# Early expert tiles of a PEER layer: stores from another queue, fetches behind the low halves, one wait ahead of all three passes

### What does this kernel compute?

```python
q = (xt @ w_q).reshape(T, PEER_HEADS, 2, PEER_HALF)
s = jnp.einsum('thpc,hpnc->thpn', q, sub_keys)
...
best_s, pos = lax.top_k(cand_s, PEER_TOPK)
idx = jnp.take_along_axis(cand_i, pos, axis=-1)
gate = jax.nn.softmax(best_s.astype(jnp.float32), axis=-1).astype(xn.dtype)
...
act = jax.nn.gelu(jnp.einsum('tkd,td->tk', u_tab[ib], xb), approximate=False)
return jnp.einsum('tk,tkd->td', act * gb, v_tab[ib])
```

### What was edited?

Three things in `routing`. The store of each gelu tile is issued by SyncE instead of ScalarE; SyncE's order becomes, for each tile n, the load of tile n+6 and then the store of tile n (before, the load of tile n+4 stood at that place). GpSimd makes the low halves of a batch ahead of the row fetches of that batch, and the first batch fetches two rows instead of four. On TensorE the wait for the low half stands ahead of the first pass, and the three passes are interleaved by slice. No arithmetic is added or removed.

```diff
+                def store_gelu(n):
+                    banks.wait_taken(sp, ("up", n))
+                    sp.dma_start(gelus[n], ge[:, n % 2, 0:TU]).then_inc(nxt.ge_out[n % 2], 16)
+
...
-                for n in range(2, FIRST + NU):
+                def tile(n):
+                    if n + 6 < EARLY + NU:
+                        load_u(n + 6)
+                    store_gelu(n)
+
+                for n in range(2, 6):
                     load_u(n)
+                for n in range(FIRST):
+                    tile(n)
                 for n in range(NB_):
                     for t in ups_of[n]:
-                        load_u(t + NU)
+                        tile(t)
                     if n % 2:
                         store_gates(n)
...
-                for n in range(EARLY - LAST + NU, EARLY + NU):
-                    load_u(n)
+                for n in range(EARLY - LAST, EARLY):
+                    tile(n)
...
                 for n in range(LATE):
-                    for k in range(fetched, min(NS, fetched + (DOTS if n else 2 * DOTS))):
+                    for t in ups_of[n]:
+                        pool_low(t)
+                    for k in range(fetched, min(NS, fetched + DOTS)):
                         up_rows.fetch(pool, k)
                         fetched += 1
-                    for t in ups_of[n]:
-                        pool_low(t)
...
                 def up(n):
                     g = ("up", n)
                     banks.wait_free(pe, g)
-                    pe.wait_ge(u_hi, n + 1)
+                    wait_low(pe, n)
                     q, out = n % 2, banks.bank(g)[:, 0:TU]
                     for k in range(KD):
                         w = slice(k * P, (k + 1) * P)
                         nc.tensor.matmul(out, uh[:, q, w], m.xh[:, k, P + NS:], start=(k == 0), stop=False)
                         nc.tensor.matmul(out, uh[:, q, w], m.xl[:, k, P + NS:], start=False, stop=False)
-                    wait_low(pe, n)
-                    for k in range(KD):
-                        w = slice(k * P, (k + 1) * P)
                         t = nc.tensor.matmul(out, ul[:, q, w], m.xh[:, k, P + NS:], start=False, stop=(k == KD - 1))
                     t.then_inc(done, 1)
...
                     nc.scalar.activation(ge[:, n % 2, 0:TU], banks.bank(("up", n))[:, 0:TU],
                                          ACT.Gelu).then_inc(banks.taken["act"], 1)
-                    banks.wait_taken(act, ("up", n))
-                    act.dma_start(gelus[n], ge[:, n % 2, 0:TU]).then_inc(nxt.ge_out[n % 2], 16)
```

### What does the profiler show before the change?

One profiled execution on the slowest core, in us unless ns is written; L12 is line 12 of the kernel. 1 busy time (PEld: TensorE's weight loads), 2 busy tenths in 40 slices (PEclk: granted clock), 3 DMA queues, 4 the chain that ended last, 5 costly groups with the idle time before them and its releaser, 6 DMA issues.

```text
span 1530.3 us, 25321 instructions
## 1 busy us (share of the span) xinstructions
PE 1451.6 (95%) x9438; PEld 1311.3 (86%) x9438; DVE 1275.8 (83%) x2444; ACT 829.3 (54%) x1571; POOL 504.4 (33%) x425
## 2 busy tenths in 40 slices
PE   7999699999999999999998989999989999999999
PEld 6898578779999999998998979999868888888887
DVE  4538778675799899999868949999979999998996
ACT  4453454133244667777767754444546565655653
POOL 4111620010177867776731103222212222221210
PEclk9999999999999999999999999999999999999999
DMA  5230001321266898999999999999999999999993
GB/s 185 93 98 1 8 30 61 135 97 70 75 192 231 283 321 301 346 340 311 334 353 386 384 350 352 380 380 324 386 408 410 410 409 411 409 411 409 410 390 105
DMA packets 168440, 420.49 MB, mean 275 GB/s; under 512 B 12897, under 2 KB 100097, under 8 KB 151681
## 3 DMA queue, kind: packets, MB, share of 16 engines
q1 hardware_dynamic: 125632, 234.06, 42.3%
q0 software_dynamic: 27712, 167.82, 28.3%
q10 hardware_dynamic: 14976, 17.05, 3.1%
HBM read 372.44 MB, written 46.40 MB: 274 GB/s over the span
## 4 chain that ended last, share of the span: by engine, by line
PE 47%; DVE 15%; DMA 6%; POOL 2%; issue 1%; ACT 1%; SPq 0%; ACTq 0%; DVEq 0%; POOLq 0%
PE bank L2426 7%; PE bank L2428 7%; PE bank L2427 7%; PE banks L2426 3%; PE banks L2428 3%; PE banks L2427 3%; PE bank L2102 3%; PE bank L2097 3%; PE bank L2098 3%; DVE pair_rows L1885 2%; DMA u_raw<-in_peer_u 2%; DVE onehot_i L2238 2%; DVE onehot_j L2238 2%; PE bank L2414 2%; PE bank L2415 2%; PE bank L2416 2%
## 5 line engine op out<-in xcount | busy, mean ns | idle before, releaser
L2097 PE MATMUL bank<-x_hi,u_split 128*128 128x320 f32 x832 | 253.4, 316 | 1.6 <-ACT u_split L2157 1.6
L2098 PE MATMUL bank<-x_lo,u_split 128*128 128x320 f32 x832 | 246.8, 309 | 0.0
L1804 POOL DMA_INDIRECT scores<-in_peer_uv,pair_index x86 | 106.3, 1236 | 389.0 <-DVE pair_sum L1828 387.9
L2473 ACT ACTIVATE act_tile<-onehots 128x384 f32<-128x384 f32 x128 | 124.3, 971 | 82.1 <-DVE act_lo L2515 78.4
L2097 PEld LDWEIGHTS bank<-x_hi,u_split 128*128 128x128 f32 x832 | 157.9, 190 | 2.6 <-issue 2.6
L2098 PEld LDWEIGHTS bank<-x_lo,u_split 128*128 128x128 f32 x832 | 157.2, 189 | 0.0
L2102 PE MATMUL bank<-x_hi,u_split 128*128 128x320 f32 x832 | 142.1, 312 | 13.2 <-POOL u_split L2008 13.2
L2102 PEld LDWEIGHTS bank<-x_hi,u_split 128*128 128x128 f32 x832 | 128.1, 190 | 15.3 <-POOL u_split L2008 15.3
L2008 POOL TENSOR_TENSOR u_split<-u_raw,u_split 128x1024 fp32r<-128x1024 f32 x41 | 98.8, 2412 | 79.9 <-DVE u_split L2008 58.2
L2426 PE MATMUL bank<-v_hi,act_hi 128*128 128x512 f32 x304 | 119.5, 393 | 1.5 <-DVE v_lo L2502 1.4
L2428 PE MATMUL bank<-v_hi,act_lo 128*128 128x512 f32 x304 | 119.1, 392 | 0.0
(11 more groups left out here) (433 smaller groups left out, 4055.7 us busy)
## 6 DMA issues: line engine op xcount, KB each, us to landing
v_raw<-in_peer_v SPq DMA_DIRECT2D x128, 512.0 KB, 10.8
u_raw<-in_peer_u SPq DMA_DIRECT2D x64, 512.0 KB, 7.1
u_raw_more<-in_peer_u SPq DMA_DIRECT2D x64, 512.0 KB, 7.1
gates<-gate_stage SPq DMA_DIRECT2D x24, 1024.0 KB, 7.4
onehots<-gates SPq DMA_DIRECT2D x32, 768.0 KB, 11.4
early_gelus<-early_gelu ACTq DMA_DIRECT2D x104, 160.0 KB, 5.4
gelu_tile<-early_gelus SPq DMA_DIRECT2D x104, 160.0 KB, 11.2
w_raw<-in_w_in SPq DMA_DIRECT2D x9, 1024.0 KB, 5.2
```

What stands on the lines that cost most here:

```text
L1804: pool.indirect_dma_start(self.slot(k), None, self.table, bass.IndirectOffsetOnAxis(ap=self.sidx[:, k:k + 1], axis=0)).then_inc(self.lande ...
L2097: nc.tensor.matmul(out, uh[:, q, w], m.xh[:, k, P + NS:], start=(k == 0), stop=False)
L2098: nc.tensor.matmul(out, uh[:, q, w], m.xl[:, k, P + NS:], start=False, stop=False)
L2473: nc.scalar.activation(af[n % 2][:], gt[:, it % 2, :, jj], ACT.Copy).then_inc(gate_cols, 1)
```

### How fast was the old version?

| | |
|---|---|
| time, median of 3 runs | 1533.91 us (1532.0 to 1535.83) |
| profiled execution, its own time | 1532.0 us |
| its span in the profile | 1530.3 us |
| TensorE matmul busy (PE) | 1451.6 us, 95% of the span |
| VectorE busy (DVE) | 1275.8 us, 83% |
| ScalarE busy (ACT) | 829.3 us, 54% |
| GpSimd busy (POOL) | 504.4 us, 33% |
| tiles and gate batches in `routing` | from 410 to 903 us of the span |
| landing of a gelu store of 160 KB (median) | 5.4 us |
| landing of a u tile of 512 KB (median) | 7.1 us |

### Did it help?

New time over old: 1.034, so slower.

The changed kernel takes 1587.51 us (median of 4 runs, 1579.07 to 1590.8) against 1534.15 us before (the median of the three runs above and a fourth): a ratio of 1.034, with a 95% interval of 1.0297 to 1.0384. It is slower by 53 us; its profiled span is 1586.6 us against 1530.3.

The account below looks back on a forecast made before the run. The prediction took TensorE as nearly full from 410 to 903 us, with VectorE nearly as full. Opening 4, late first dots 10 and loop 22, less gains of 13, made about +23 us: 1,557 us, range 1,534 to 1,582.

Parts of the forecast that it names:

- The opening tiles: First 27 expert tiles on TensorE: low halves late for the first pass, 0.1 to 0.2 us a tile, +3 to 5 us.
- Late rows: GpSimd's row fetches lose their lead of four, delaying VectorE's dots; entered the sum as 10 plus 22 us.
- the late first dots: First batch on VectorE: first two fetches stand behind two more low halves, so dots come 7 to 13 us later.
- the loop's term: Later batches: about 20 us round four tiles, 5.1 a tile against 4.55; +14 to 31 us over 56 tiles.
- The row by which the lead of before was judged: First batch, kernel before: VectorE waited for a fetch landing at 513.91 us, even with four rows fetched ahead.
- the forecast turn: Each batch: low, two fetches landing in 7.2 us, dots, one-hots, gate products, next split; about 20 us.
- The gains: TensorE's 13.2 us of low-half waits and ScalarE's 24.0 us of weight-tile waits shrink, returning 10 to 15 us.
- The rival: Rows still land before VectorE needs them, only the gains remain: 1,515 us; faster was given 0.14.
- The stores "may cost a few": Gelu stores on SyncE's queue, behind loads and a later low half, may cost a few us; no term in the sum.

### Why was the prediction right in its direction and wrong in its size?

The forecast was 1,557 us, 23 us slower, in a range that ended at 1,582. The kernel took 1587.51 us, 53 us slower.

**The main cause.** The row fetches lost two rows of lead, one batch of eight tokens, and with that they became part of a closed loop through GpSimd, the transfer, VectorE and ScalarE. The new fetch order alone (low halves ahead of the fetches, two rows fewer), in the kernel before, took 1590.23 us, a ratio of 1.0378 (1.0343 to 1.0413), with 82.1 us of VectorE waiting for rows. With two more rows fetched in the first batch, and all else the same, it took 1537.9 us, a ratio of 1.0034 (1.0016 to 1.0053), with 23.0 us. The short lead is thus needed for the loss; whether it would cost as much with the fetches ahead of the low halves was not run. In the changed kernel VectorE waits 71.6 us for rows, and the stretch from the first gate product to the last dot takes 297.4 us instead of 239.4.

**The opening tiles: right in kind, priced low.** The prediction said that a low half which was in time for the third pass would be late for the first, and that the 27 opening tiles would lose 3 to 5 us. Its own rows gave less: 3.69 us until the low half and 3.52 us of one tile make 7.2 us for two tiles, not 7.4, so 0.1 us a tile. The first gate product, which stands behind the opening, came 5.4 us later (515.1 to 520.5 us), and 6.9 us later counted from each kernel's first tile (410.4 and 408.9 us). With TensorE's order of before put back into the changed kernel it came at 513.6 us, which puts this loss down to the single wait ahead of all three passes.

**Late rows: the right mechanism, mis-sized; this step failed.** The prediction put the late first dots at 7 to 13 us and the loop behind them at 14 to 31 us, about 32 us as the two terms entered the sum. The new fetch order alone cost 57 us. In the changed kernel the first dots of the first batch came 15.4 us later (512.23 to 527.65), and with the new fetch order alone 5.5 us later. The row by which the lead of before was judged had been waited for only 0.47 us; the longer wait, 4.94 us, was for the row ahead of it. The larger miss is the loop's term: it stood in the sum with 22 us, and from the first dots to the last dot 290.2 us passed instead of 242.3, 47.9 us more. These are 51 tiles (29 batches, two tiles each, one in every fourth): 5.7 us a tile against 4.75, where 5.1 against 4.55 had been assumed; no row shown gives the 4.55.

One turn of the loop runs from a row's fetch to its dot, to the one-hot that VectorE makes behind it, to ScalarE's gating and split, and to GpSimd's low half and the fetch behind that, two batches later. The forecast length of a turn, about 20 us, was right: two batches took 20.0 us on average. What it had wrong is how many tiles a turn holds. It counted four, but as every fourth batch has only one tile, two batches hold 3.5 on average, and 20.0 us for 3.5 tiles are the 5.7 us measured. The landing of the rows wasn't the cause: its median is 6.8 us in the changed kernel, where 7.2 had been assumed.

```profile
pair_rows<-in_peer_uv,up_index POOLq DMA_INDIRECT x64, 6.8
```

The same count says why two more rows help: a turn then goes round three batches, 5.25 tiles on average, and 20 us for these would be 3.8 us a tile (an estimate), less than the 4.75 that a tile took before, so that the loop would no longer set the pace.

The way round was not quite the forecast one either. The prediction went from the one-hots over TensorE's gate product to the next split, and left out that ScalarE splits the next tile behind its gating, and that the gating itself waits for VectorE's one-hot. In the turn that was traced a row took 9.65 us from issue to dot, ScalarE was idle for 4.96 us until the one-hot was there, gated at 668.51 us and split at 669.69. GpSimd's next low half began at 670.81, after 5.56 us of idle time, and the next fetches came behind it. So there the loop closes through ScalarE without waiting for a tile of TensorE, and that the forecast turn had the right length is partly luck. The Trainium skill (PSUM — Partial Sum Buffer, section Engine vs sequencer instructions) says that "ScalarE/VectorE/GpSimdE queues are strict FIFO"; the trace agrees, with the split right behind the gating.

**The gains: partly there, but not added to the sum as supposed.** Thirteen microseconds were taken off for TensorE's shorter waits and for earlier loads of weight tiles. TensorE's waits for low halves did shrink, from 13.2 to 7.3 us, and ScalarE's 24.0 us of waits for u tiles are gone. But TensorE's waits ahead of the gate products grew from 12.9 to 58.0 us, and the stretch from the last dot to the load of the next stage's gates gave back only 4.7 us. ScalarE waited for its stores instead: 52.0 us, 41.1 of them in that stretch, and 4.7 before. What the new order of loads and stores brought shows only where the rows are late: with ScalarE's stores and SyncE's old order put back into the changed kernel it took 1596.65 us, 9 us more, a ratio of 1.0424 (1.0376 to 1.0472) beside 1.034 (1.0297 to 1.0384), so that the two intervals just touch. The rival, that rows still land in time and the gains are left alone, did not occur; its 1,515 us was also 19 us below the kernel before, more than the 10 to 15 us put on the gains.

**The stores "may cost a few": too small, and dependent on the rest.** In the kernel before, the stores alone took 1545.66 us, a ratio of 1.0105 (1.0059 to 1.015), with 110.2 us of ScalarE waiting for them. The store of tile n stands in SyncE's order behind a load that waits for the low half of tile n+2, so it starts late, and ScalarE needs its buffer again at tile n+2.

**The parts do not add.** With GpSimd's fetch order of before put back, the changed kernel still took 1564.29 us, 31 us above the kernel before; nearly half of that lies ahead of the first gate product (14.9 us), where the stores alone lost nothing (514.1 us instead of 515.1). TensorE's single wait was not run alone, so its share of the rest stays open. In the whole change these costs are largely hidden, probably since VectorE's late rows hold the same engines up: the whole change (1587.51 us) is no slower than its fetch order alone (1590.23 us).

### What carries over to other kernels?

A gather's lead is not only a matter of its latency. Once the fetch stands behind work that depends on what the gathered rows release, the lead has to cover the whole loop, on every in-order queue that it passes. Trace that loop engine by engine, with each queue's order, and count how many tiles a turn really holds before costing it: here a turn of 20 us round four tiles would have cost some 13 us over 51 tiles (5.0 us a tile against 4.75, an estimate), and round 3.5 tiles it cost 47.9 us. And two rows fetched once, in the first batch, were worth 52 us here (1590.23 to 1537.9 us), so the prologue of such a pipeline is read before its steady state.

### What did the runs show of the hardware?

The late rows cost TensorE some of its clock as well. The changed kernel from 668 to 690 us (busy us and instructions of PE, PEld, DVE, ACT and POOL, then the granted clock, the DMA share, GB/s):

```profile
668.00:676.00 8.00, 5.55 (x40) 5.32 (x40) 7.93 (x38) 4.79 (x12) 4.30 (x3) 1.00 0.56 188
676.00:680.00 4.00, 0.86 (x4) 0.89 (x5) 4.00 (x12) 2.06 (x5) 0.00 (x0) 0.75 1.00 336
680.00:685.00 5.00, 5.00 (x22) 5.00 (x22) 4.97 (x28) 2.25 (x7) 2.41 (x1) 0.52 0.90 271
685.00:690.00 5.00, 5.00 (x38) 5.00 (x37) 5.00 (x16) 3.03 (x7) 2.33 (x1) 1.00 0.22 86
```

After a stretch in which TensorE was busy for 0.86 of 4 us, the granted clock was 0.52, nearly all of it at the lower level of 1.2 GHz, and 22 matmuls filled 5 us where 38 did next at 1.00 (eight of these are the shorter ones of gate products; those of the tiles started 0.27 us apart at 0.52 and 0.15 us apart at 1.00). Over the whole execution the mean granted clock is 0.976 against 0.985 before. TensorE's busy time grew from 1451.6 to 1471.9 us with the same matmuls. The lead shows in the clock as well: with the new fetch order alone in the kernel before, the mean granted clock was 0.970 to 0.974 in four executions, and with two more rows in the first batch 0.980 to 0.985 in ten.
